# Norm statistics with tokens on partitions, in the input, layer and final norm of a two-layer encoder step

### What does this kernel compute?

```python
def rmsnorm(x, g):
    y = xf * lax.rsqrt(jnp.mean(xf * xf, axis=-1, keepdims=True) + NORM_EPS)
    return (y * g.astype(jnp.float32)).astype(x.dtype)

def layernorm(x, g, b):
    mu = jnp.mean(xf, axis=-1, keepdims=True)
    xc = xf - mu
    y = xc * lax.rsqrt(jnp.mean(xc * xc, axis=-1, keepdims=True) + NORM_EPS)
    return (y * g.astype(jnp.float32) + b.astype(jnp.float32)).astype(x.dtype)

def conv_module(u, buf, w_in, w_dw, b_dw, g_ln, b_ln, w_out):
    a, gl, z = jnp.split(u @ w_in, 3, axis=-1)
    v = a * jax.nn.sigmoid(gl)
    ...
    y = jax.nn.silu(layernorm(y, g_ln, b_ln))
    out = (y * jax.nn.silu(z)) @ w_out
...
    # layer 0: h = x + rmsnorm(conv_module(rmsnorm(x, g_pre)), g_post)
    # layer 1: h = h + rmsnorm(mla_mixer(rmsnorm(h, g_pre)), g_post)
```

### What does the change do?

In the input norm, the layer norm and the final norm the sum over channels is taken with the data as the stationary operand and a single column of ones (a slice of `sel`) as the moving one, so that 272 sums come out in three columns of at most 91 partitions. Mean, variance, root and reciprocal are computed on these three columns. Three matmuls per half (`spread`), with the column broadcast to 128 columns as stationary operand and a piece of the identity as moving one, put the result back on all partitions. The second half's reciprocal of the layer norm is spread from inside the output projection, ahead of channel tile 6 (`k == KD - 2`), and in the input norm ahead of tile 7. In the final norm ScalarE copies the spread result from PSUM to SBUF for GpSimd, and one tile of the last half changes its place in VectorE's order. The other norms stay as they are. The diff, with declarations and renamed arguments left out:

```diff
@@ -62,6 +62,10 @@
+TOKENS = ((0, 91), (91, 91), (182, 90))
+ROWS = TOKENS[0][1]
+SELS = 2 * len(TOKENS)
+
@@ -75,7 +79,8 @@
 GLU_AHEAD = (0, 3, 6, 6, 6, 6, 15)
-YMEAN, YSQ = (7, 4), (0, 1)
+YSUMS = (7, 5)
+YMEAN = (4, 7)
@@ -92,8 +97,8 @@
 UNITS = U_BO + 2 * KD
-FINAL_DVE, FINAL_POOL = ((0, 1, 2, 3), (4, 5, 6, 7, 3)), ((4, 5, 6, 7), (0, 1, 2))
-Y_ORDER = ((0, 4, 1, 5, 2, 3, 6, 7), (4, 0, 5, 6, 1, 7, 3, 2))
+FINAL_DVE, FINAL_POOL = ((0, 1, 2, 3), (3, 4, 5, 6, 7)), ((4, 5, 6, 7), (0, 1, 2))
+Y_ORDER = ((0, 4, 1, 5, 2, 3, 6, 7), (3, 0, 4, 5, 1, 6, 7, 2))
 F_EVACS = 12
@@ -110,7 +115,7 @@
 LN_RSTD = 5
-SILU_BANKS = ((6, 3), (6, 7))
+SILU_BANKS = ((6, 3), (6, 4))
 O_FIRST = 3
...
@@ -378,6 +391,13 @@
+
+        def one_at(c, n):
+
+            return sel[:, SELS - 1 - c:SELS - 1 - c + n]
+
+        def ymean(b):
+            return ps[:, YMEAN[b], 0:HB]
@@ -561,13 +581,18 @@
+            def token_sqrt(n):
+
+                act.wait_ge(var_done, n + 1)
+                nc.scalar.activation(tvar[0:ROWS, n, :], tvar[0:ROWS, n, :], ACT.Sqrt).then_inc(sqrt_done, 1)
+
             xsquare(5)
-            sqrt_of(N_IN, 0)
+            token_sqrt(N_IN)
             xsquare(6)
...
@@ -677,15 +702,8 @@
-            def mean_square(b):
-
-                act.wait_ge(ymean_done, b + 1)
-                nc.scalar.activation(rstd_b[:, blk(b)], ps[:, YMEAN[b], 0:HB], ACT.Square, scale=1.0 / D).then_inc(msq_done, 1)
-
-            mean_square(0)
             hi(act, U_AO + KD - 1)
             evac_z(KD - 1)
-            mean_square(1)
@@ -702,8 +720,7 @@
             for b in range(NB):
-                act.wait_ge(var_done, N_LN + b + 1)
-                nc.scalar.activation(var_b[:, blk(b)], ps[:, YSQ[b], 0:HB], ACT.Sqrt).then_inc(sqrt_done, 1)
+                token_sqrt(N_LN + b)
                 if b == 0:
@@ -911,11 +928,19 @@
                 hi(act, U_BO + KD + i)
+            def rstd_copy(b):
+
+                act.wait_ge(frstd_put, b + 1)
+                nc.scalar.activation(rstd_b[:, blk(b)], ps[:, 4 + b, 0:HB], ACT.Copy).then_inc(rstd_copied, 1)
+
                 if n == 12:
-                    sqrt_of(N_F, 0)
-            sqrt_of(N_F + 1, 1)
+                    token_sqrt(N_F)
+                if n == 13:
+                    rstd_copy(0)
+            token_sqrt(N_F + 1)
+            rstd_copy(1)
@@ -930,6 +955,9 @@
             nc.vector.memset(ones[:], 1.0).then_inc(const_set, 1)
+            nc.vector.memset(sel[:], 0.0).then_inc(const_set, 1)
+            dve.wait_ge(const_set, 2)
+            nc.vector.memset(sel[:, SELS - 1:SELS], 1.0).then_inc(const_set, 1)
@@ -940,9 +968,13 @@
-                s = slice(0, T) if b is None else blk(b)
-                dst = var_b[:, s] if b is not None else two(var_b[:])
+                dst = var_b[:, blk(b)] if b is not None else two(var_b[:])
                 nc.vector.tensor_scalar(dst, src, 1.0 / count, EPS, ALU.mult, ALU.add).then_inc(var_done, 1)
+
+            def token_variance(n, bank):
+
+                nc.vector.tensor_scalar(tvar[0:ROWS, n, :], ps[0:ROWS, bank, 0:len(TOKENS)], 1.0 / D, EPS,
+                                        ALU.mult, ALU.add).then_inc(var_done, 1)
@@ -956,13 +988,17 @@
+            def token_inverse(n):
+                dve.wait_ge(sqrt_done, n + 1)
+                nc.vector.reciprocal(trstd[0:ROWS, n, :], tvar[0:ROWS, n, :]).then_inc(rstd_done, 1)
+
             dve.wait_ge(xstat_done, 1)
-            variance(N_IN, ps[:, 4, 0:HB], D, 0)
-            inverse(N_IN, None, 0)
+            token_variance(N_IN, 4)
+            token_inverse(N_IN)
@@ -973,11 +1009,13 @@
                 b, k = divmod(n, KD)
-                if n == 5:
+                if n == 4:
                     dve.wait_ge(xstat_done, 2)
-                    variance(N_IN + 1, ps[:, 5, 0:HB], D, 1)
-                if n == KD:
-                    inverse(N_IN + 1, None, 1)
+                    token_variance(N_IN + 1, 5)
+                if n == 6:
+                    token_inverse(N_IN + 1)
+                if k == 0:
+                    dve.wait_ge(xrstd_put, b + 1)
                 if n >= 2:
@@ -1052,18 +1090,23 @@
-                sums = ps[:, YSQ[b], 0:HB]
-                dve.wait_ge(msq_done, b + 1)
+                w = len(TOKENS)
+                sums, squares = ps[0:ROWS, YSUMS[b], 0:w], ps[0:ROWS, YSUMS[b], w:2 * w]
+                mean, square, var = tmean[0:ROWS, b, :], tsquare[0:ROWS, b, :], tvar[0:ROWS, N_LN + b, :]
                 dve.wait_ge(ystat_done, b + 1)
-                n = link(nc.vector.scalar_tensor_tensor(out=sums, in0=sums, scalar=1.0 / D, in1=rstd_b[:, blk(b)],
+                nc.vector.tensor_scalar(mean, sums, -1.0 / D, None, ALU.mult).then_inc(tmean_done, 1)
+                dve.wait_ge(tmean_done, b + 1)
+                n = link(nc.vector.tensor_tensor(square, mean, mean, ALU.mult))
+                dve.wait_ge(dve_self, n)
+                n = link(nc.vector.scalar_tensor_tensor(out=var, in0=squares, scalar=1.0 / D, in1=square,
                                                         op0=ALU.mult, op1=ALU.subtract))
                 dve.wait_ge(dve_self, n)
-                nc.vector.tensor_scalar(sums, sums, 0.0, EPS, ALU.max, ALU.add).then_inc(var_done, 1)
+                nc.vector.tensor_scalar(var, var, 0.0, EPS, ALU.max, ALU.add).then_inc(var_done, 1)
                 b, k = divmod(n, KD)
-                return link(nc.vector.scalar_tensor_tensor(out=y[:, k, blk(b)], in0=ps[:, YMEAN[b], 0:HB], scalar=-1.0 / D,
-                                                           in1=y[:, k, blk(b)], op0=ALU.mult, op1=ALU.add))
+                dve.wait_ge(ymean_put, b + 1)
+                return link(nc.vector.tensor_tensor(y[:, k, blk(b)], ymean(b), y[:, k, blk(b)], ALU.add))
@@ -1073,18 +1116,21 @@
             moments(1)
-            inverse(N_LN, None, 0)
+            token_inverse(N_LN)
             centred = centre(0)
                 following = centre(n + 1) if n + 1 < 2 * KD else 0
+                if n == 0:
+                    token_inverse(N_LN + 1)
                 if n == KD:
-                    dve.wait_ge(ln_norm, KD)
-                    inverse(N_LN + 1, None, 1)
+                    gate(n - 1)
+                if k == 0:
+                    dve.wait_ge(yrstd_put, b + 1)
                 dve.wait_ge(dve_self, centred)
                 centred = following
-                if n >= 1:
+                if n >= 1 and n != KD:
                     gate(n - 1)
@@ -1321,17 +1367,19 @@
                 dve.wait_ge(fstat_done, b + 1)
-                variance(N_F + b, ps[:, 4 + b, 0:HB], D, b)
-                inverse(N_F + b, rstd_b, b)
-
-
+                token_variance(N_F + b, 4 + b)
+                token_inverse(N_F + b)
+                if b:
+                    dve.wait_ge(frstd_put, NB + 1)
                 dve.wait_ge(f_evac, F_EVACS)
                     m = tiles[i]
-                    rstd = rstd_b[:, blk(b)]
+                    rstd = ps[:, 4, 0:HB] if b and m < 4 else rstd_b[:, blk(b)]
+                    if m >= 4 or not b:
+                        dve.wait_ge(rstd_copied, b + 1)
                     if b and m >= 4:
@@ -1510,7 +1558,7 @@
             for b in range(NB):
-                pool.wait_ge(rstd_done, N_F + b + 1)
+                pool.wait_ge(rstd_copied, b + 1)
                 pool.wait_ge(f_evac, F_EVACS)
@@ -1529,19 +1577,34 @@
         def _(pe):
-            def sums(bank, src, k, done=None):
-
-                ins = nc.tensor.matmul(ps[:, bank, 0:HB], ones[:], src, start=k == 0, stop=k == KD - 1)
-                if done is not None:
-                    ins.then_inc(done, 1)
-
-            pe.wait_ge(const_set, 1)
+            def token_sums(bank, c, width, src, first, last):
+
+                for i, (at, n) in enumerate(TOKENS):
+                    ins = nc.tensor.matmul(ps[0:n, bank, c:c + width], src[:, at:at + n], one_at(i, width),
+                                           start=first and i == 0, stop=last and i == len(TOKENS) - 1)
+                return ins
+
+            def spread(dst, columns):
+
+                for i, (at, n) in enumerate(TOKENS):
+                    ins = nc.tensor.matmul(dst[:, at:at + n], columns[0:n, i:i + 1].to_broadcast([n, P]), eye[0:n, 0:n],
+                                           start=True, stop=True)
+                return ins
+
+            def rstd_spread(n, bank, done):
+
+                pe.wait_ge(rstd_done, n + 1)
+                spread(ps[:, bank, 0:HB], trstd[:, n, :]).then_inc(done, 1)
+
+            pe.wait_ge(const_set, 3)
                 pe.wait_ge(xsum1_done if b else xsum_done, 4)
-                nc.tensor.matmul(ps[:, 4 + b, 0:HB], ones[:], y[:, 0, blk(b)], start=True, stop=True).then_inc(xstat_done, 1)
+                token_sums(4 + b, 0, len(TOKENS), y[:, 0, blk(b)], True, True).then_inc(xstat_done, 1)
             xstat(0)
+            pe.wait_ge(pool_set, 2)
+            rstd_spread(N_IN, 4, xrstd_put)
```

(62 more changed lines are left out.)

12 lines of the change are left out of this document (7 added, 5 removed).

### Where does the old version spend its time?

One profiled execution on the slowest core, in us unless ns is written; L12 is line 12 of the kernel. 1 busy time (PEld: TensorE's weight loads), 2 busy tenths in 40 slices (PEclk: granted clock), 3 DMA queues, 4 the chain that ended last, 5 costly groups with the idle time before them and its releaser, 6 DMA issues.

```text
span 595.9 us, 10872 instructions
## 1 busy us (share of the span) xinstructions
PE 540.7 (91%) x4060; PEld 494.8 (83%) x4060; DVE 425.6 (71%) x837; ACT 305.3 (51%) x732; POOL 304.1 (51%) x281
## 2 busy tenths in 40 slices
PE   0899999999896799889999998899999999899992
PEld 0899999999856799888999997687778778579992
DVE  4889998999998967897578021756876877873144
ACT  6766265385476874655335325355445355537220
POOL 4778778898899750774629731101300301416034
PEclk9899999999999799999999999999999999999997
DMA  7423223223305310350224232030030040121003
GB/s 253 127 71 109 76 74 96 83 56 94 91 1 145 118 52 2 105 149 11 55 88 125 87 88 60 6 86 19 2 91 19 0 127 20 53 54 54 1 30 122
DMA packets 31397, 43.17 MB, mean 72 GB/s; under 512 B 5840, under 2 KB 21744, under 8 KB 31344
## 3 DMA queue, kind: packets, MB, share of 16 engines
q1 hardware_dynamic: 31344, 42.47, 24.3%
HBM read 37.25 MB, written 3.10 MB: 68 GB/s over the span
## 4 chain that ended last, share of the span: by engine, by line
PE 56%; DVE 22%; POOL 7%; issue 7%; ACT 4%; SPq 3%; DMA 2%; POOLq 0%; DVEq 0%; ACTq 0%
PE ps L462 14%; PE ps L464 13%; PE ps L463 13%; DVE ps L1029 8%; POOL part L1386 4%; PE ps L1754 4%; PE ps L1795 3%; PE ps L1775 3%; ACT probs L866 1%; DVE probs L1280 1%; POOL rtop_lo L453 1%; DVE ps L956 1%; POOL rlow_lo L453 1%; DVE rowmax L1253 1%; SPq L518 1%
## 5 line engine op out<-in xcount | busy, mean ns | idle before, releaser
L453 POOL TENSOR_TENSOR rlow_lo<-stage,rlow_hi 128x384 fp32r<-128x384 f32 (+2 forms) x88 | 97.8, 1128 | 194.8 <-ACT rlow_hi L447 194.7
L462 PE MATMUL ps<-act_hi,rlow_hi 128*128 128x272 f32 (+1 forms) x368 | 110.1, 299 | 14.1 <-issue 6.6
L1029 DVE SCALAR_TENSOR_TENSOR ps<-v,vecs,ps 128x574 f32<-128x574 f32 x162 | 118.3, 812 | 0.0
L462 PE MATMUL ps<-act_hi,rtop_hi 128*128 128x272 f32 x384 | 111.9, 291 | 3.0 <-DVE v L1000 1.7
L464 PE MATMUL ps<-act_hi,rtop_lo 128*128 128x272 f32 x384 | 111.1, 289 | 0.0
L463 PE MATMUL ps<-act_lo,rtop_hi 128*128 128x272 f32 x384 | 110.5, 288 | 0.0
L464 PE MATMUL ps<-act_hi,rlow_lo 128*128 128x272 f32 (+1 forms) x368 | 108.3, 294 | 0.0
L463 PE MATMUL ps<-act_lo,rlow_hi 128*128 128x272 f32 (+1 forms) x368 | 108.2, 294 | 0.0
L462 PEld LDWEIGHTS ps<-act_hi,rlow_hi 128*128 128x128 f32 (+1 forms) x368 | 70.7, 192 | 16.4 <-issue 8.8
L462 PEld LDWEIGHTS ps<-act_hi,rtop_hi 128*128 128x128 f32 x384 | 72.2, 188 | 4.0 <-POOL rtop_lo L453 2.0
L453 POOL TENSOR_TENSOR rtop_lo<-stage,rtop_hi 128x384 fp32r<-128x384 f32 (+1 forms) x56 | 64.1, 1169 | 22.1 <-ACT rtop_hi L447 22.1
(11 more groups left out here) (191 smaller groups left out, 1223.6 us busy)
## 6 DMA issues: line engine op xcount, KB each, us to landing
stage<-w_in SPq DMA_DIRECT2D x64, 192.0 KB, 2.6
stage<-w_bi SPq DMA_DIRECT2D x24, 256.0 KB, 2.7
stage<-w_ao SPq DMA_DIRECT2D x16, 256.0 KB, 3.1
stage<-w_bo SPq DMA_DIRECT2D x16, 256.0 KB, 2.7
stage<-w_qb SPq DMA_DIRECT2D x16, 192.0 KB, 2.6
xT<-x_t SPq DMA_DIRECT2D x4, 544.0 KB, 5.4
y_out<-xT SPq DMA_DIRECT2D x16, 136.0 KB, 1.8
stage<-w_kb SPq DMA_DIRECT2D x8, 256.0 KB, 2.6
```

Of the source, the lines that this page charges most:

```text
L453: nc.gpsimd.tensor_tensor(l, stage[:, u % STAGES, 0:unit_cols(u)], h.bitcast(F32), ALU.subtract).then_inc(lo_done, 1)
L462: nc.tensor.matmul(out, wh, xh, start=start, stop=False)
L1029: ins = nc.vector.scalar_tensor_tensor(out=dst, in0=src, scalar=tap, in1=dst, op0=ALU.mult, op1=ALU.add)
```

### How fast was the old version?

| | before |
|---|---|
| median of the runs | 595.87 us |
| span of the profiled execution, which is its own time | 595.9 us |
| TensorE busy | 540.7 us (91%) |
| VectorE busy | 425.6 us (71%) |
| ScalarE busy | 305.3 us (51%) |
| GpSimd busy | 304.1 us (51%) |
| chain that ended last | PE 56%, DVE 22%, POOL 7%, issue 7%, ACT 4% |

### What did the forecast say?

TensorE was taken to bound most of the kernel, idling in the three norms' chains of small steps. Input -0.9, layer norm +0.65 and final norm -1.2 summed to -1.45 us: 594.4 us, range 592.4 to 596.6 us.

### Did it help?

New time over old: 1.0111, so slower.

| | before | after |
|---|---|---|
| median of the runs on one chip | 596.38 us (595.82 to 597.32) | 603.43 us (601.72 to 603.69) |
| ratio of the times, 95% interval | | 1.0111 (1.0091 to 1.0131) |
| profiled execution: its span | 595.9 us | 601.6 us (its time 603.37) |
| TensorE busy | 540.7 us (91%) | 552.7 us (92%) |
| VectorE busy | 425.6 us (71%) | 415.4 us (69%) |

The account below looks back on a forecast made before the run.

Parts of the forecast that it names:

- The layer norm's first SiLU: Layer norm: two roots only slightly earlier, ScalarE's weight copies and table load behind them; first SiLU 1.4 us earlier.
- The stall behind the second half's spread: Output projection: spread waits for tile 6, fifth output's bank free 7.45 us later; 2.05 us stall, net 0.65 us lost.
- The input norm: Input norm: chain 1.1 us shorter, GpSimd's low parts still hold tiles seven and eight; second half begins about 0.9 us earlier.
- the forecast 1.1: Input norm: the chain gets 1.1 us shorter, with a spread at 0.5 to 0.7 us, up to 1.3 at half clock.
- the clock drops, small matmuls as dear as wide ones: Stall at tiles 6 and 7 drops TensorE's clock, no input gain: 597.3 us; chance 0.15 for slower by over 0.2%.
- The final norm: Final norm: 1.86 us reciprocal and two short passes go, a spread and 0.4 us copy come; 1.2 us won.

Follow-up runs that it names:

- the mended layer norm of the fastest kernel: Kernel before plus TensorE fills, narrow first input half and last final half, changed layer norm (second spread at tile 4, PSUM operands, first reciprocal's spread earlier): 593.93 us, 0.9954.

### Why was the prediction wrong?

**Main cause.** The kernel became 1.11% slower (603.43 us against 596.38) because the norms' arithmetic moved from VectorE onto TensorE, where it ran at half clock for the most part, stands in one queue with everything else that TensorE does, and came with a full clock later or a half clock earlier for the matmuls around it. In the layer norm's chain 8.35 us on end are TensorE's sums and spreads, at a granted clock of 0.51, in place of a chain in which VectorE's reciprocal was 1.85 us. Of the 5.8 us by which the span grew, 3.1 lie in the layer norm up to the fifth output of the projection behind it, 1.1 in the input norm, and -0.1 in the final norm; 0.4 lie in the first transfers and 1.2 between 480 and 552 us, in code that the change leaves alone. Made alone, the layer norm's part cost 4.0 us of time (1.0067), the input norm's 1.4 (1.0024), the final norm's -0.2 (0.9996).

**The layer norm's first SiLU, forecast 1.4 us earlier: this step failed, it came 1.4 us later.** The forecast names ScalarE's roots, weight copies and table load as what limits the gain, and prices a spread by itself. It didn't lay the new matmuls in TensorE's order: behind the last convolution tile, six groups of three narrow pairs and two mean spreads stand in front of the first reciprocal's spread. At full clock a group takes 0.46 us, as long as the single wide pair it replaces, and at half clock 0.92; a spread takes 0.65 to 0.8 or 1.3 to 1.6 us. In the changed kernel the clock fell 1.55 us behind that tile, while before it fell 8.7 us behind it, with the sums long done. Both halves of the explanation were tried. Taking the first half's reciprocal and spread ahead of the second half's mean shortened first mean to first normalised tile from 5.82 to 4.54 us. And the earlier the clock fell, the later the first mean came, in six kernels with these sums: a fall 0.69, 0.75, 1.44, 1.55, 2.04 and 2.28 us behind the last convolution tile gave 3.39, 3.34, 2.71, 2.62, 2.19 and 2.19 us. With both in its favour (order mended, fall at 2.28 us) the first SiLU came at 6.98 us, 0.55 us earlier than in the kernel before.

**The stall behind the second half's spread ahead of channel tile 6 of the output projection, forecast 2.05 us: right, and near in size.** From that spread to the fifth output it took 7.72 us, where 7.45 had been forecast (6.9 us read in the trace before from the end of the reciprocal, 204.8 us, to the end of the copy that begins at 211.27, and a spread). First SiLU to fifth output grew by 1.72 us (17.10 to 18.82). With the spread ahead of tile 4 instead it was 17.47 us, and the kernel took 599.97 us beside 597.15 for the kernel before: 0.51% more instead of 1.11%.

**The input norm, forecast -0.9 us: this step failed, it was +1.1 us in the trace and +1.4 in time.** The first half won 0.6 us of the forecast 1.1, as its spread took 1.56 us at half clock where at most 1.3 had been allowed. What failed is that the second half would then begin 0.9 us earlier: its first normalised tile came 1.3 us later (19.98 us behind the first square instead of 18.72). Its narrow sum and its spread stand between weight matmuls, VectorE's steps for it had changed places, and the weight matmuls around the sum were 0.227 us apart until 22.9 us, before until 18.3. With the second half as before and the first alone narrow the kernel took 595.71 us beside 596.01 for the kernel before, so the loss lies in the second half. Part of it is the clock: filling that brought the full clock for the first weight matmuls gave 0.9986 with the norms as they were. Six narrow pairs added at the place of that sum to the kernel before kept the spacing wide until 22.5 us and cost 2.1 us (1.0036), 1.89 us of which they took themselves. But the clock isn't all: with both halves narrow and the full clock from 17.8 us on, one trace still had the second half begin at 19.28 us and the first sigmoid at 28.4 us, where five with the full clock from 22.4 to 23.5 us had 28.5 to 29.1 and four with the norm as before 27.4 to 28.0. With VectorE's old order as well the second half began at 18.05 us, but that kernel's time was no better (1.0031 beside 1.0024), so how the rest divides between order and spread isn't shown. The prediction named "the clock drops, small matmuls as dear as wide ones" as its strongest slow case, at 597.3 us: the right mechanism at a fifth of the size (1.4 us over the kernel before, where 6.6 were measured), with the drop put behind the layer norm, at tiles 6 and 7 of the output projection, where the trace had the full clock again from 203.8 us on, and not into the sums themselves.

**The final norm, forecast -1.2 us: this step failed by its missing term.** The end won 1.04 us, nearly as forecast. But the first half's narrow sum and spread lie in the final projection's weight stream, which took 0.92 us longer (15.88 us against 14.96); the forecast's sum has only the steps of the last chain and leaves these two at nothing. With only the last half narrow the two stretches were 25.67 us, against 26.50 before and 26.38 with both.

**Short VectorE steps, not in the forecast.** With both inputs in SBUF the 91x3 square took 0.75 us, and the variance's last step, with its one input there, 1.04, each ending with a GpSimd subtraction; with an input in PSUM they took 0.16 us. The time didn't change (1.0055 against 1.0051), as TensorE's matmuls were the later of the two.

**Open.** What decides the moment at which the clock falls or returns: with one wide pair ahead of the narrow sum it still returned at 22.8 us only, and two kernels with narrow sums in both halves had it at 18 us. One of those showed 0.4 to 1.0 us less in its traced input stage than the traces of the kernels with that norm as before, and yet 1.0031 in time. Where the 1.2 us between 480 and 552 us come from (other traces have -1.3 to +0.9 there, and a 3.4 us dip of the clock, worth about 1.3 us, comes and goes from trace to trace near 370 and 520 us). And why the clock fell 1.6 us later in the mended layer norm of the fastest kernel (593.93 us beside 596.02 for the kernel before) than in the same code elsewhere, which took 25.30 us to the fifth output and not 23.70.

### What carries over to other kernels?

A reduction moved from 128x272 elements to three columns saves VectorE's time and not TensorE's: three narrow float32 pairs cost as much as one of 272 columns (0.46 us), and a spread back comes on top, so lay every new matmul in TensorE's order and price it at half clock before counting the reciprocal as won. Where TensorE would have been idle (the input norm's first half, the end of the kernel) it gained a little, 0.9991 of the time each and 0.9987 together, about as much as the uncertainty, and it cost where the matmuls stood in a weight stream or where several groups stood ahead of the first result. When a step moves onto the busiest engine, look at the granted clock and at the spacing of equal matmuls around it, not only at the step.

### What did the runs show of the hardware?

- Three pairs of 3 or 6 moving columns took 0.46 us together at full clock, as much as one pair of 272 columns, and 0.92 us at half; a spread of three pairs with 91 columns took 0.65 to 0.8 and 1.3 to 1.6 us. So a narrow pair here cost about 0.15 us at full clock (an estimate, a third of the 0.46 us).
- TensorE's clock can be at half (1.2 GHz) while its row is busy throughout: 7.00 of 7.00 us at a granted clock of 0.51, in a stretch of narrow sums and spreads. The page "TensorE: Matmul & The Clock Gate" of the Trainium skill (Part 1) says that the throttled state is the default and that activity releases it; the traces agree, with the first weight matmuls 0.227 us apart, 0.126 once the clock is full, and 0.126 almost from the first on when matmuls of ones had run before. They add the case above, half clock in a stretch in which the row is busy throughout.
- Matmuls of ones where TensorE would have been idle, 24 pairs of 128 columns ahead of the first sum and nine of 272 behind it, had the clock up for the first weight matmuls and gave 0.14% of the whole time; 36 pairs of 128 columns that ran until 11.4 us, past the time of the first sum, made the kernel 0.38% slower.
- A VectorE step of 0.16 us on 91x3 elements took 0.75 and 1.04 us when its inputs were in SBUF and GpSimd was at work, up to 1.22 us in one trace. The page "SBUF — State Buffer" of the Trainium skill (section "Who interferes with whom") says that a VectorE instruction with two SBUF inputs waits for the whole of a GpSimd instruction that reads SBUF and was issued first, and that a tensor_scalar can be drawn in as well; the trace agrees, as the steps ended with GpSimd's subtractions and fell to 0.16 us with an operand in PSUM.
- The profile's clock row shows 1.00 before its first record of the clock: in the changed kernel that record is at 22.9 us, and until then the spacing of matmuls told the clock and the row didn't.
